# Second rows by gate diagonals on TensorE, a root diagonal for the norm, its gain in the convolution's weights

**Profile.** How to read it: one execution, slowest core, us unless ns; L and a number is a source line. 1 busy time by engine, 2 the same in 40 slices (tenths; PEclk the granted TensorE clock), 3 DMA queues, 4 the chain that set the end, 5 groups by cost and what they waited for, 6 DMA issues and landing times.

```text
span 1134.8 us, 20705 instructions
## 1 busy us (share of the span) xinstructions
PE 1015.6 (90%) x8807; PEld 800.3 (71%) x8807; DVE 410.9 (36%) x905; ACT 312.0 (27%) x725; POOL 191.4 (17%) x190
## 2 busy tenths in 40 slices
PE   6999999989899899978777589999998999877875
PEld 5999998965798755544443489999998755444541
DVE  5233464247435611101101865465337311111106
ACT  6245344347315121211112522212113221111110
POOL 7343313111000222222110000000000322221110
PEclk9999999989899999989999789999999999999998
DMA  7422112420593799999998822424769799999996
GB/s 229 98 77 95 59 45 93 115 95 2 178 378 137 277 410 416 414 415 418 416 417 316 206 78 57 112 76 148 286 104 352 286 417 416 414 418 417 415 412 252
DMA packets 115013, 282.83 MB, mean 249 GB/s; under 512 B 22866, under 2 KB 70014, under 8 KB 98504
## 3 DMA queue, kind: packets, MB, share of 16 engines
q1 hardware_dynamic: 105192, 263.64, 62.7%
q0 software_dynamic: 9728, 17.85, 4.3%
HBM read 270.55 MB, written 27.02 MB: 262 GB/s over the span
## 4 chain that ended last, share of the span: by engine, by line
PE 67%; DMA 14%; SPq 9%; DVE 6%; issue 2%; ACT 1%; POOL 1%; DVEq 0%; POOLq 0%; ACTq 0%
DMA w<-in_w_dram 13%; PE banks L1109 12%; PE banks L1014 11%; PE banks L943 10%; PE banks L711 10%; PE banks L710 6%; SPq L411 6%; PE banks L1025 5%; SPq L414 2%; PE banks L682 2%; DVE H L1918 1%; PE banks L904 1%; PE banks L888 1%; PE banks L1008 1%; PE banks L871 1%
## 5 line engine op out<-in xcount | busy, mean ns | idle before, releaser
L1014 PE MATMUL banks<-w,xgT 128*64 128x256 f32 x2048 | 242.9, 394 | 58.5 <-DMA w<-in_w_dram 57.4
L1014 PEld LDWEIGHTS banks<-w,xgT 128*64 128x64 f32 x2048 | 161.5, 142 | 150.0 <-issue 58.8
L1840 DVE TENSOR_TENSOR hh<-banks,sg 128x128 f32<-128x128 f32 x64 | 18.7, 292 | 379.1 <-ACT sg L1379 379.1
L1025 PE MATMUL banks<-w,hT 128*64 128x512 f32 x512 | 117.0, 598 | 0.3
L614 POOL DMA_INDIRECT y_rows<-ys,yidx x60 | 59.8, 996 | 331.8 <-ACT ys L1394 316.3
L1109 PE MATMUL banks<-xc_hi,wc_hi 128*128 128x272 f32 x384 | 110.2, 289 | 0.3 <-DVE xc_lo L1463 0.3
L1109 PE MATMUL banks<-xc_lo,wc_hi 128*128 128x272 f32 x384 | 110.0, 289 | 0.0
L1109 PE MATMUL banks<-xc_hi,wc_lo 128*128 128x272 f32 x384 | 109.1, 294 | 0.9 <-DVE wc_lo L1931 0.9
L610 POOL DMA_INDIRECT xr<-x_rows,gidx x32 | 33.8, 1055 | 408.6 <-DVE yidx L1817 399.5
L600 POOL TENSOR_TENSOR wab_lo<-wab,wab_hi 128x512 fp32r<-128x512 f32 x56 | 77.1, 1409 | 128.0 <-ACT wab_hi L1187 127.4
L711 PE MATMUL banks<-wab_hi,xc_hi 128*128 128x256 f32 (+1 forms) x320 | 93.1, 291 | 3.7 <-DVE xp_lo L1463 2.1
(11 more groups left out here) (302 smaller groups left out, 1826.6 us busy)
## 6 DMA issues: line engine op xcount, KB each, us to landing
w<-in_w_dram SPq DMA_DIRECT2D x192, 1024.0 KB, 23.6
wab<-in_w_in_ab_dram SPq DMA_DIRECT2D x13, 1024.0 KB, 5.4
wc<-in_w_in_c_dram SPq DMA_DIRECT2D x24, 512.0 KB, 5.8
yab<-y_rows SPq DMA_DIRECT2D x16, 512.0 KB, 7.1
wo<-in_w_out_ab_dram SPq DMA_DIRECT2D x4, 1024.0 KB, 7.3
x_rows<-xf SPq DMA_DIRECT2D x8, 512.0 KB, 4.6
wo<-in_w_out_c_dram SPq DMA_DIRECT2D x4, 1024.0 KB, 5.3
H<-in_x_prompt_dram SPq DMA_DIRECT2D x4, 512.0 KB, 8.3
```

The costliest lines, as they stand in the source:

```text
L1014: last = pe.matmul(bank[hb][64 * f:64 * f + 64, 0:2 * P].rearrange("p (w j) -> p w j", w=2), xgT[i][:, k, 64 * ab:64 * ab + 64], w13[s][:, ...
L1025: last = pe.matmul(bank[6 + ab][64 * n:64 * n + 64, :], hT[ab][:, 64 * f:64 * f + 64], w2s[s][:, f, n * 512:(n + 1) * 512], start=f == 0, ...
```

**Old kernel.**

| | before |
|---|---|
| median of 3 runs | 1134.76 us (1133.42 to 1137.11) |
| the profiled execution: its own time | 1136.52 us |
| the profiled execution: span of the core | 1134.8 us |
| TensorE matmul busy | 1015.6 us (90%) |
| VectorE busy | 410.9 us (36%) |
| ScalarE busy | 312.0 us (27%) |
| GpSimd busy | 191.4 us (17%) |
| chain that ended last, by engine | TensorE 67%, DMA 14%, SyncE's queue 9%, VectorE 6% |

**Reference program.**

```python
def rmsnorm(x, gain):
    y = x * lax.rsqrt(jnp.mean(x * x, axis=-1, keepdims=True) + RMS_EPS)
    return y * gain

def short_conv(xn, w_in, conv_w, w_out, prev):
    z = xn @ w_in                       # 1024 -> 3 x 1024
    bg, cg, h = jnp.split(z, 3, axis=-1)
    up = jnp.concatenate([prev, cg * h], axis=1)
    conv = sum(up[:, j:j + T] * conv_w[j] for j in range(CONV_WIDTH))
    return (bg * conv) @ w_out, up[:, -(CONV_WIDTH - 1):]

# hier_moe: gates (top-1 group, top-2 experts in it), then
h = silu(xt @ w1[e]) * (xt @ w3[e]) * gates[:, e]
out = sum over e of h @ w2[e]
...
hp = hp + hier_moe(rmsnorm(hp, norm_ffn[0]), ...)                 # end of layer 0
mix_p, cp = short_conv(rmsnorm(hp, norm_mix[1]), w_in_c[0], ...)  # start of layer 1
hp = hp + mix_p
hp = hp + hier_moe(rmsnorm(hp, norm_ffn[1]), ...)                 # the end
```

**Patch.** The gate diagonal of a block is the identity times the frames' second gates; with it TensorE adds the second rows into the bank in which `last_pair_rows` accumulates (blocks 0 to 2 in layer 0, all five in layer 1), and `returned` handles only the first row of these blocks. The root diagonal is the identity times the frames' reciprocal roots; a product of `H` with it replaces the norm's product and the transpose. The gain is multiplied into the convolution's weights instead, in `conv_hi` and `conv_lo`, by eight instructions each. The first convolution weights are loaded before the rows come back, the second ones after all rows; the broadcast load of the gain ahead of them goes, and the row loads no longer wait for the last expert's weights. The order of the blocks' steps changes on every engine. Two output weight tiles lie elsewhere, and expert 3 of layer 1 is loaded a step earlier.

```diff
             sp.dma_start(vc[:], cache_a_v[0, 0].rearrange("t h d -> t (h d)")).then_inc(cache_in, 16)
+            with nc.allow_non_contiguous_dma(reason="one gain of each feature"):
+                sp.dma_start(cgain[:], norm_mix[1].rearrange("(k p) -> p k", p=P)).then_inc(gmix_in, 16)
...
                 if l == 0:
-                    sp.wait_ge(g_mm, 2 * PAIRS)
-                    sp.dma_start(gmix[:], norm_mix[1:2, :].partition_broadcast(P)).then_inc(gmix_in, 16)
-                    sp.wait_ge(w2_in[SLOTS[0][(NE - 1) % 6]], 16 * fetched(0, NE - 1))
+                    sp.wait_ge(y_mm, 27)
+                    conv_load(0, 0)
                 sp.wait_ge(cnt_ok, l + 1)
...
                         sp.dma_start(yab[c][0:ROWS[c], i, :], both[first:first + ROWS[c], :]).then_inc(rows_in[c], 16)
-                    if l == 0 and c in (2, 4):
-                        s = c // 2 - 1
-                        sp.wait_ge(y_mm, 27 + s)
-                        conv_load(s, s)
+                if l == 0:
+                    sp.wait_ge(y_mm, 28)
+                    conv_load(1, 1)
...
             sp.wait_ge(op_mm, OQ * NC + 2 * NC)
+            first_load(1, 3)
             with nc.allow_non_contiguous_dma(reason="two frames of each feature"):
...
                         sp.dma_start(dst[0, 0, r, :].rearrange("(k p) -> p k", p=P), tails[:, j, :, r]).then_inc(out_dma, 16)
-            sp.wait_ge(op_mm, OQ * NC + 3 * NC)
-            first_load(1, 3)
             mixture(1)
...
                 low = 6 if c % 2 == 0 else 4
-                if n == 2:
-                    low = CONV_BANKS[c]
                 if n == 0 and c > 1:
                     pe.wait_ge(xt_d, NC * n + c - 1)
-                if n == 2 and c > 2:
-                    pe.wait_ge(xt_d, NC * n + c - 2)
                 for half in range(2):
...
                                             ident[0:ROWS[c], 0:ROWS[c]])
+                    last.then_inc(xt_mm, 1)
+
+            def scaled_transpose(c):
+
+                pe.wait_ge(xn_ok, NC * 2 + c + 1)
+                n, scale = ROWS[c], root_diag[c % 4][0:ROWS[c], 0:ROWS[c]]
+                for half in range(2):
+                    for kk in range(4):
+                        k = 4 * half + kk
+                        last = pe.matmul(bank[CONV_BANKS[c] + half][:, kk * P:kk * P + n], H[0:n, c, k * P:(k + 1) * P], scale,
+                                         start=True, stop=True)
                     last.then_inc(xt_mm, 1)
...
                         w = toks_T[c // 2][half, c % 2, ab, :] if c < 4 else toks_T4[half, ab, :]
-                        last = pe.matmul(bank[b + n][0:ROWS[c], :], w, ys[2 + ab][half, :], start=ab == 0, stop=ab == 1)
+                        last = pe.matmul(bank[b + n][0:ROWS[c], :], w, ys[2 + ab][half, :], start=ab == 0, stop=ab == 1 and c not in GATED[l])
+                if c not in GATED[l]:
+                    last.then_inc(cb_mm, 1)
+
+            def second_rows(l, c):
+
+                b, m = COMBINE_BANKS[c], ROWS[c]
+                pe.wait_ge(rk_ok, 3 * l + 3)
+                pe.wait_ge(rows_in[c], 16 + 32 * (l + 1))
+                for n in range(2):
+                    last = pe.matmul(bank[b + n][0:m, :], gate_diag[c][0:m, 0:m], yab[c][0:m, 1, n * 512:(n + 1) * 512], start=False, stop=True)
                 last.then_inc(cb_mm, 1)
             mixture(0)
-            for c in range(3):
-                last_pair_rows(0, c)
+            last_pair_rows(0, 0)
+            last_pair_rows(0, 1)
+            second_rows(0, 0)
+            last_pair_rows(0, 2)
+            second_rows(0, 1)
...
                 for k in range(KT):
-                    for j, (w, x) in [(j, ((wc_hi, xc_hi), (wc_hi, xc_lo), (wc_lo, xc_hi))[j]) for j in terms]:
+                    for j, (w, x) in [(j, ((wc_hi, xm_hi), (wc_hi, xc_lo), (wc_lo, xm_hi))[j]) for j in terms]:
                         last = pe.matmul(bank[3 * half + a][:, 0:HALF], w[s][:, k, a, :], x[:, k, half * HALF:(half + 1) * HALF],
...
                 pe.wait_ge(xt_d, NC * 2 + c)
-            norm_transpose(2, 0)
-            norm_transpose(2, 1)
+            scaled_transpose(0)
+            second_rows(0, 2)
+            scaled_transpose(1)
             pe.wait_ge(h_ok, NC + 2)
             last_pair_rows(0, 3)
-            norm_transpose(2, 2)
             frames_ready(1)
             last_pair_rows(0, 4)
+            scaled_transpose(2)
             pe.wait_ge(wc_hi_ok, 1)
...
             conv_terms(0, 0, 2, (0, 1))
+            scaled_transpose(3)
+            scaled_transpose(4)
             pe.wait_ge(wc_lo_ok, 1)
-            for a in range(2):
+            for a in range(3):
                 conv_terms(0, 0, a, (2,))
-            norm_transpose(2, 3)
-            norm_transpose(2, 4)
-            conv_terms(0, 0, 2, (2,))
             frames_ready(NC)
...
                 last_pair_rows(1, c)
-            pe.wait_ge(h_ok, 3 * NC + 1)
             last_pair_rows(1, 4)
+            for c in (0, 1, 2, 4):
+                second_rows(1, c)
             pe.wait_ge(h_ok, 3 * NC + 2)
             last_pair_rows(1, 3)
+            second_rows(1, 3)
...
                         act.activation(ys[e % 4][:], bank[6 + ab][:, :], ACT.Copy).then_inc(ys_ok, 1)
-                if l == 0:
-                    act.activation(sg[1][:, 0:1], epsc[:, 0:1], ACT.Sqrt)
                 o = ov[l]
...
-            def conv_hi(m):
-                act.wait_ge(wc_in[m % 2], 48 * (m // 2 + 1))
-                act.activation(wc_hi[m % 2][:], wc[m % 2][:], ACT.Copy).then_inc(wc_hi_ok, 1)
+            def conv_hi(m, rows=range(KT)):
+                if rows[0] == 0:
+                    act.wait_ge(wc_in[m % 2], 48 * (m // 2 + 1))
+                for k in rows:
+                    last = act.activation(wc_hi[m % 2][:, k, :, :], wc[m % 2][:, k, :, :], ACT.Copy, scale=cgain[:, k:k + 1])
+                if rows[-1] == KT - 1:
+                    last.then_inc(wc_hi_ok, 1)
...
                 out_hi(1, q)
+            act.activation(sg[1][:, 0:1], epsc[:, 0:1], ACT.Sqrt)
+            act.wait_ge(gmix_in, 32)
+            conv_hi(0)
             square(2, 0)
             square(2, 1)
-            conv_hi(0)
+            mixer_in_hi(2, [0])
             square(2, 2)
-            mixer_in_hi(2, range(3))
-            conv_hi(1)
-            for c in (3, 4):
-                square(2, c)
-            mixer_in_hi(2, (3, 4))
+            mixer_in_hi(2, [1])
+            mixer_in_hi(2, [2])
+            square(2, 3)
+            conv_hi(1, range(4))
+            square(2, 4)
+            mixer_in_hi(2, [3])
+            conv_hi(1, range(4, KT))
+            mixer_in_hi(2, [4])
             for m in range(KT):
...
+            def root_scale(c):
+                n = ROWS[c]
+                dve.wait_ge(rt_ok, NC * 2 + c + 1)
+                tie(dve.reciprocal(rstd[:, c:c + 1], rms[:, c:c + 1]))
+                if c == 4:
+                    dve.wait_ge(xt_mm, NXT * 2 + 2)
+                dve.tensor_scalar(root_diag[c % 4][0:n, 0:n], ident[0:n, 0:n], rstd[0:n, c:c + 1], None, ALU.mult).then_inc(xn_ok, 1)
+
             def mixer_in_lo(n, lo, chunks=range(NC)):
+                hi = xc_hi if n == 0 else xm_hi
                 for c in chunks:
...
                                                  bank[low + half][:, :].rearrange("p (k t) -> p k t", k=4)[:, :, 0:ROWS[c]],
-                                                 xc_hi[:, 4 * half:4 * half + 4, t].bitcast(F32), ALU.subtract)
+                                                 hi[:, 4 * half:4 * half + 4, t].bitcast(F32), ALU.subtract)
                     last.then_inc(xt_d, 1)
...
+                for c in GATED[l]:
+                    n = ROWS[c]
+                    last = dve.tensor_scalar(gate_diag[c][0:n, 0:n], ident[0:n, 0:n], gate[1][0:n, c:c + 1], None, ALU.mult)
+                last.then_inc(rk_ok, 1)
                 if l == 0:
                     returned(0, 0)
+                    combine(0, 0)
                     returned(0, 1)
-                    combine(0, 0)
+                    combine(0, 1)
+                    root_scale(0)
                     returned(0, 2)
-                    combine(0, 1)
-                    norm(2, 0)
+                    root_scale(1)
                     combine(0, 2)
-                    norm(2, 1)
-                    norm(2, 2)
-                    mixer_in_lo(2, xc_lo, range(3))
+                    mixer_in_lo(2, xc_lo, [0])
                     returned(0, 3)
+                    root_scale(2)
+                    mixer_in_lo(2, xc_lo, [1])
                     combine(0, 3)
+                    mixer_in_lo(2, xc_lo, [2])
+                    returned(0, 4)
+                    root_scale(3)
+                    combine(0, 4)
                     conv_lo(0)
-                    returned(0, 4)
-                    combine(0, 4)
-                    norm(2, 3)
-                    norm(2, 4)
+                    root_scale(4)
```

(23 more changed lines are left out.)

**After the run.** The kernel needs nearly the same time, 0.41% more.

The kernel after takes 1139.61 us in the median of 12 runs (1137.30 to 1142.97), the kernel before 1134.49 us beside it (12 runs): a ratio of 1.0041, 95% interval 1.0030 to 1.0052. It is slower by 0.4%. The profiled execution took 1141.98 us, with a span of 1140.3 us.

What follows compares the result with a forecast made beforehand. The prediction took VectorE's chain of waits to bound the stretch before the convolution, and TensorE to become the limit at the end. 5.5 us of gain less 0.5 less 1 made about 4 us: 1131.0 us, range 1125.5 to 1137.0.

Steps and rivals of the forecast that it cites:

- TensorE's stall in the convolution: Convolution: TensorE may stall up to 0.5 us in each of six blocks; counted as 0.5 us of loss in all.
- its slack of 1.4 us: Convolution: the next weights' split ends on VectorE at 688.68, TensorE's block near 690.10, a slack of 1.4 us.
- its growth by the eight pieces: Convolution: splitting the next weights in eight pieces on ScalarE and VectorE takes 1.1 to 1.9 us more together.
- First stretch: Between the first mixture and the convolution: chain of waits mostly through VectorE; 5.5 us of gain expected.
- 9 less 3.5 less 0.7 plus 1: Before the convolution: VectorE saving 9 us, round trips 3.5 back, first weights' eight pieces 0.7 more, row loads 1.
- The saving on VectorE: Before the convolution: three second rows removed and five norms shrunk to diagonals of about 0.25 us, about 9 us less work.
- the round trips: Before the convolution: second rows on TensorE, root diagonals between ScalarE's roots and TensorE's products; 3.5 us given back.
- these three terms: Before the convolution: VectorE's 9 us saving, the 3.5 us of round trips and the 0.7 us for the first weights' pieces.
- the row loads: Before the convolution: no longer wait for the last expert's weights, but queue behind 1.5 MB of convolution weights; counted 1 us.
- The end: TensorE becomes the limit with ten steps, 18 us from 1113.85; last addition near 1133 instead of 1131.7; 1 us loss.
- The strongest way to the other side: Round trips eat the first stretch's whole gain while stalls and tail stay: about 1138 us; slower by over 0.3% had 0.19.

**Why the prediction was wrong.**

It forecast 1131.0 us and a faster kernel; the kernel became slower, 1139.61 us, outside the range. The main cause is the convolution: from the copy of its first block's second half to the last such copy it takes 133.30 us instead of 126.66, since the low part of the next weights comes later than TensorE needs it. With the weights split again by one instruction on each engine (and the gain left out) the same stretch took 126.88 us and the kernel 0.9964 of the time before; with the eight pieces kept, and only ScalarE's copy of the block's first half moved ahead of them, it took 127.41 us and the kernel 0.9983.

- **The step that failed: TensorE's stall in the convolution, put at up to 0.5 us in each of six blocks and counted as 0.5 us in all; the stretch became 6.64 us longer.** The forecast saw the series that makes the next weights ready (load, high part on ScalarE, copy, VectorE's products, low part on VectorE), its slack of 1.4 us against TensorE's block, and its growth by the eight pieces. It put that growth at 1.1 to 1.9 us, and 2.4 came (4.16 and 4.33 us instead of 2.77 and 3.36), which alone is more than the slack. Two things were left out. The load was taken as fixed, while in the first of these blocks the high part could start only 8.70 us after the block before instead of 7.62; so the low part came 2.0 us late, 1.4 less 3.4. Why that load took longer is open: in the kernel with layer 1's second rows put back on VectorE, whose convolution is the same code, it was 7.72. And a wait was priced by its length alone. The waits of TensorE's products for low parts are 3.8 us in sum; after the one of 2.1 us the granted clock fell from 1.00 to a mean of 0.66 over 5 us, and that block lost 1.8 us beyond the wait. The other 1.1 us, 0.2 to 0.3 in each of four later blocks, came at a granted clock of 1.00 and are not explained.
- The splits' growth, put on the number of instructions alone, is 0.20 us for each of seven more on ScalarE (1.39 us) and 0.14 us for each of seven more on VectorE (0.97 us); both operations also gained a product with the gain. The Trainium skill (VectorE: DVE Perf Modes, section The TRN2 errata) says that operations of these two engines on SBUF pay a fixed cost per instruction, so that many small tiles pay it for each; by its 224 cycles at 1.2 GHz for ScalarE, 0.19 us as an estimate, this trace agrees.
- **First stretch (from the copy of the last expert's rows in layer 0 to the copy of the first convolution block's second half), 5.5 us of gain expected: 3.91 us came.** The forecast's own terms, 9 less 3.5 less 0.7 plus 1, make 5.8. The saving on VectorE, some 9 us, was about right (from the first row addition to the last low part of the frames 34.61 to 26.52 us busy, with the split's eight pieces in it), and so were the round trips between TensorE, ScalarE and VectorE in kind: VectorE waits 3.80 us for one set of second rows that stands behind another block's products. Between these two points the kernel gained 6.14 us (41.08 to 34.94), more than the 4.8 of these three terms. Part of that is luck, since the forecast had no term for the clock: its mean was 0.79 of full speed over this time before and 0.95 after. Before, the convolution's first unbroken run of 144 products took 20.24 us, its first 4 us at a granted clock of 0.50 (1.2 GHz), where a block of 144 takes 18.1 at 1.00; by that the clock is worth about 2 us of the gain, an estimate that no run isolates. The miss stands in the row loads, counted as 1 us earlier. SyncE spends 592.73 to 613.33 on issuing the convolution's weights and reaches the rows at 614.65, as before (614.85); the rows then queue behind those 1.5 MB, and VectorE's first addition starts 4.60 us after the last expert's copy instead of 2.97, 1.6 us later where 1 us was counted as won. How much of this the stretch paid is not shown: the chain of waits runs through TensorE there, which adds the second rows without a break until 627.31, and VectorE's next step waits 0.90 us for it. Another 0.6 us lies behind the last low part.
- **The end (from the last expert's copy in layer 1 to the end of the last addition), 1 us of loss expected: 1.96 us came.** The mechanism was right, TensorE in place of VectorE as the limit, at 1.8 us for a block's second rows as the forecast had it (7.25 us for four). With layer 1's second rows back on VectorE this stretch took 19.06 us instead of 20.94. By its own figures, a last addition that ends near 1133 instead of 1131.7, the forecast had 1.3 us and counted 1. The rest is TensorE's ten steps, 18.26 us instead of 18, and the last addition, which ended 1.65 us behind them where the forecast left 1.2.
- **Left out:** 1.04 us more between the convolution and the first gathered frames of layer 1's mixture. It came in the two kernels whose convolution stalled and in none of the four others, as a first gather of frames that took 4.3 us from issue to landing instead of 3.3; its mechanism is open.
- **The strongest way to the other side** named the round trips as what would eat the gain, and about 1138 us as the time. The forecast's own 0.5 and 1 us of loss, without the gain, make only 1136.3. The measured time lies near 1138 by another way: the round trips left 3.91 us standing; the stalls, which it took as small, ate it.

**What to carry to other kernels.**

What is prepared one step ahead of a saturated stage (load, split, split) has a slack, counted from the end of the block that releases the load to the use: here the series took 16.7 us of a block of 18.1. Added work is held against that slack, less what the load varies by (from the block's end to the start of the first split the same load took 7.62 to 8.91 us in four kernels), and not against the engines' busy shares. An earlier start of the stage takes nothing from it, as the load moves with the block: with the splits by one instruction each the convolution stood 4.9 us earlier in the trace than before, and TensorE waited 0.2 us. Work added to an engine that is 30% busy costs time when it stands in such a series, and little when the order lets another step overlap it: moving one copy of 0.4 us ahead of eight pieces gave back 5.9 of 6.6 us. The Trainium skill (Perfetto Trace Analysis, section Optimizing Scalar/DVE Operations) says that where these two engines are not saturated but make bubbles on others, breaking up instructions may let work end sooner; here TensorE waits for one signal behind all eight pieces, and the trace shows the opposite, 2.4 us later.

**What was not expected of the hardware.**

A wait of 2.1 us on TensorE was followed by products at about half speed: 20 in the 5 us around the restart (granted clock 0.66), 42 in the next 5 us (1.00). The block lost 3.9 us for it. After waits of 0.2 to 1.1 us in the same place the granted clock stayed at 1.00; in the kernel with layer 1's second rows on VectorE, whose waits were as long in sum but none over 1.12 us, the convolution took 1.36 us less.

SyncE was held 20.60 us over the issue of three loads of 0.5 MB (2.8, 14.3 and 3.4 us) while the loads of expert weights were under way, so a load that is placed early in its program can hold all that follows it. Before, the same three loads, issued once the expert weights had landed, took 8.75 us.
